# Half of the down-product adds moved from VectorE into PSUM, with ScalarE carrying the rows there and back

**Profiler page.** The page is one execution under the profiler, slowest core; times in us unless marked ns, Lnnn a source line. Parts: engine busy times, 40 slices in busy tenths (PEclk is TensorE's granted clock), DMA queues, the critical chain, the costliest instruction groups (busy, mean ns, idle before and its releaser), DMA issues.

```text
span 2658.7 us, 47276 instructions
## 1 busy us (share of the span) xinstructions
PE 2588.7 (97%) x18469; PEld 2276.9 (86%) x18469; DVE 1830.7 (69%) x3335; ACT 1221.3 (46%) x2267; POOL 28.0 (1%) x72
## 2 busy tenths in 40 slices
PE   8999999999999999789999999999999998999998
PEld 7878777777777777589999998999999998999997
DVE  4666776677667657587677677766666667777766
ACT  3435555655655656444243436424343345433444
POOL 1000000000000000000000000000000000000000
PEclk9999999999999999999999999999999999999999
DMA  9356444454544646543232325413121251322321
GB/s 312 102 155 176 143 128 139 123 167 114 167 124 131 207 159 211 201 138 113 72 113 78 100 79 166 155 48 96 48 88 56 72 186 52 94 66 80 96 88 56
DMA packets 372255, 325.67 MB, mean 122 GB/s; under 512 B 13985, under 2 KB 314130, under 8 KB 369986
## 3 DMA queue, kind: packets, MB, share of 16 engines
q1 hardware_dynamic: 371650, 322.63, 39.2%
q0 software_dynamic: 384, 0.02, 0.0%
HBM read 261.09 MB, written 61.51 MB: 121 GB/s over the span
## 4 chain that ended last, share of the span: by engine, by line
PE 53%; DVE 3%; ACT 1%; issue 0%; DMA 0%; DVEq 0%; ACTq 0%
PE down_ps L3363 8%; PE down_ps L3364 8%; PE down_ps L3365 8%; PE gate_ps L3368 3%; PE gate_ps L3370 3%; PE gate_ps L3369 3%; PE up_ps L3368 3%; PE up_ps L3369 3%; PE up_ps L3370 3%; PE down_ps L3370 1%; PE down_ps L3369 1%; PE down_ps L3368 1%; PE gate_ps L3363 1%; PE gate_ps L3365 1%; PE gate_ps L3364 1%; PE up_ps L3365 1%
## 5 line engine op out<-in xcount | busy, mean ns | idle before, releaser
L1679 PE MATMUL pr_p<-hT_hi_p,w_hi_p 128*128 128x512 f32 x992 | 419.5, 423 | 2.1 <-ACT w_in_sb L748 1.1
L1681 PE MATMUL pr_p<-hT_hi_p,w_lo_p 128*128 128x512 f32 x992 | 388.7, 392 | 0.0
L1680 PE MATMUL pr_p<-hT_lo_p,w_hi_p 128*128 128x512 f32 x992 | 388.5, 392 | 0.0
L3111 DVE TENSOR_TENSOR middle<-down_ps,middle 128x512 f32<-128x512 f32 x374 | 257.3, 690 | 162.2 <-PE down_ps L3365 160.3
L3363 PE MATMUL down_ps<-wd_hi,act_hi 128*128 128x512 f32 x748 | 291.5, 390 | 5.6 <-DVE act_lo L3099 5.6
L3364 PE MATMUL down_ps<-wd_lo,act_hi 128*128 128x512 f32 x748 | 291.5, 390 | 0.0
L3365 PE MATMUL down_ps<-wd_hi,act_lo 128*128 128x512 f32 x748 | 291.4, 390 | 0.0
L2947 DVE TENSOR_TENSOR w_ring<-w_in_sb,w_ring 128x512 fp32r<-128x512 f32 x264 | 181.5, 687 | 73.2 <-ACT w_ring L2659 71.3
L1679 PEld LDWEIGHTS pr_p<-hT_hi_p,w_hi_p 128*128 128x128 f32 x992 | 186.9, 188 | 42.1 <-issue 7.2
L1681 PEld LDWEIGHTS pr_p<-hT_hi_p,w_lo_p 128*128 128x128 f32 x992 | 186.6, 188 | 41.5
L1100 DVE TENSOR_TENSOR w_lo_p<-w_in_sb,w_hi_p 128x1024 fp32r<-128x1024 f32 x124 | 150.7, 1216 | 103.2 <-ACT w_hi_p L728 103.0
(11 more groups left out here) (485 smaller groups left out, 5570.3 us busy)
## 6 DMA issues: line engine op xcount, KB each, us to landing
w_in_sb<-in_w_in SPq DMA_DIRECT2D x100, 512.0 KB, 4.4
raws<-in_w_down SPq DMA_DIRECT2D x66, 512.0 KB, 3.7
w_in_sb<-in_w_gate SPq DMA_DIRECT2D x128, 256.0 KB, 3.1
w_in_sb<-in_w_up SPq DMA_DIRECT2D x128, 256.0 KB, 3.4
stream_tiles<-w_in_sb SPq DMA_DIRECT2D x96, 256.0 KB, 2.5
w_in_sb<-stream_tiles SPq DMA_DIRECT2D x16, 1280.0 KB, 7.6
w_in_sb<-mixed_tiles SPq DMA_DIRECT2D x29, 512.0 KB, 4.7
w_in_sb<-in_w_in SPq DMA_DIRECT2D x5, 2048.0 KB, 15.1
```

Source lines behind the costliest of these rows:

```text
L1679: pe.matmul(out, w_h, x_h, start=start, stop=False)
L1680: pe.matmul(out, w_h, x_l, start=False, stop=False)
L1681: return pe.matmul(out, w_l, x_h, start=False, stop=stop)
L3111: dve.tensor_tensor(part, half_ps[i % (2 * NH)], part, ALU.add).then_inc(half_added, 1)
```

**Old kernel.**

| | us |
|---|---|
| median of 3 runs | 2660.67 (2659.93 to 2666.83) |
| the profiled execution | 2660.4 |
| its span, first to last instruction | 2658.7 |
| TensorE busy | 2588.7 (97%) |
| VectorE busy | 1830.7 (69%) |
| ScalarE busy | 1221.3 (46%) |

**Task.**

```python
x = x + concat([y_a, y_b]) @ w_o            # for the last 5 tiles in this phase
h2 = rms_norm(x, norm2)
x = x + (silu(h2 @ w_gate) * (h2 @ w_up)) @ w_down     # 1024 -> 2816 -> 1024
y = rms_norm(x, final_norm)
```

**Modification.** For the halves of tiles 0, 2 and 4 of a group (`by_scalar`) the add goes. ScalarE copies the tile's columns from `acc` into the half's PSUM bank (`seed_half`), TensorE accumulates the 6 matmuls onto it (`onto` in place of `three`), and ScalarE copies the result back to `acc` (`keep_half`). VectorE adds the halves of the other tiles as before. `keep_tile` does keep and next seed for the two halves of a tile: behind keep i it seeds half i + 4, or the same tile half of the next block at the end. Two plain matmuls (`prime_halves`) ahead of block 0 and ahead of the last roles of block 22 write the two banks of `down_ps[0]`, so that later matmuls accumulate there. The semaphores `half_added`, `half_seeded` and `half_kept` are counted accordingly, and SP's list is the same.

```diff
+        def by_scalar(i):
+            return (i // NH) % 2 == 0
...
+            def seed_half(B, i):
+                gi, b = divmod(B, BLOCKS)
+                t, a = divmod(i, NH)
+                if i < NH and gi != 1:
+                    act_e.wait_ge(banks_primed, 2 if gi == LAST else 1)
+                if b == 0 and gi != LAST:
+                    act_e.wait_ge(x_loaded[t], 16 * (gi + 1))
+                if b == 0 and gi == LAST:
+                    act_e.wait_ge(wo_added, len(WO_ORDER))
+                if i >= 2 * NH:
+                    act_e.wait_ge(half_kept, kept_at(B, i - 2 * NH + 1))
+                elif B > 0:
+                    act_e.wait_ge(half_kept, kept_at(B, 0) - NH + i + 1)
+                act_e.activation(half_ps[i % (2 * NH)], acc[:, t, a * 512:(a + 1) * 512], ACT.Copy).then_inc(half_seeded, 1)
+            def keep_half(B, i):
+                t, a = divmod(i, NH)
+                act_e.wait_ge(half_done, half_at(B, i + 1))
+                act_e.activation(acc[:, t, a * 512:(a + 1) * 512], half_ps[i % (2 * NH)], ACT.Copy).then_inc(half_kept, 1)
+            def keep_tile(B, t):
+                for i in (NH * t, NH * t + 1):
+                    keep_half(B, i)
+                    if i + 2 * NH < halves_of(B):
+                        seed_half(B, i + 2 * NH)
+                    elif B % BLOCKS < BLOCKS - 1:
+                        seed_half(B + 1, i % NH)
             def y_factor(gi, t):
...
-                act_e.wait_ge(half_added, half_at(B, NH * (t + 1)))
+                if t % 2 == 0:
+                    act_e.wait_ge(half_kept, kept_at(B, NH * (t + 1)))
+                else:
+                    act_e.wait_ge(half_added, added_at(B, NH * (t + 1)))
...
                 out_hi(B, 2)
+                if b == 0:
+                    seed_half(B, 0)
+                    seed_half(B, 1)
                 if more and not late:
                     ring_hi(B + 1, 3)
                 gate12(B)
                 out_hi(B, 3)
                 if late:
                     for i in range(4):
                         ring_hi(B + 1, i)
                 if more:
                     ring_hi(B + 1, 4)
                 if b == BLOCKS - 1:
                     if wo_next:
                         split_quarter(0)
                         split_mixed(1)
                         split_mixed(2)
                     exp_and_ln()
                     for t in range(groups[gi][1]):
+                        if t == 0:
+                            keep_tile(B, 0)
+                        if t % 2 == 1 and t + 1 < groups[gi][1]:
+                            keep_tile(B, t + 1)
                         if switch and t == 1:
                             operand_hi(1, S3_T3)
                         if switch and t == 3:
                             operand_hi(1, A12_B21)
...
                         y_factor(gi, t)
...
+                else:
+                    for t in range(0, groups[gi][1], 2):
+                        keep_tile(B, t)
...
             def add_half(B, i):
...
+                if by_scalar(i):
+                    return
...
                 product(B, 3)
-                if not late:
-                    add_half(B, 0)
                 out_lo(B, 3)
                 if late:
-                    add_half(B, 0)
                     ring_lo(B + 1, 0)
-                add_half(B, 1)
-                if late:
                     ring_lo(B + 1, 1)
                     sum1(B + 1, 0)
...
-                if i >= 2 * NH:
-                    pe.wait_ge(half_added, half_at(B, i - 2 * NH + 1))
-                elif i < NH and B > 0:
-                    pe.wait_ge(half_added, half_at(B, 0))
+                if by_scalar(i):
+                    pe.wait_ge(half_seeded, kept_at(B, i + 1))
+                elif i >= 2 * NH:
+                    pe.wait_ge(half_added, added_at(B, i - 2 * NH + 1))
...
+                    last = onto(*parts) if by_scalar(i) else three(*parts, c == 0, c == PER - 1)
...
+            def prime_halves(n):
+                for i in range(NH):
+                    last = pe.matmul(half_ps[i], slot_hi(n)[:, 0], slot_hi(n).rearrange("p k i -> p (k i)"),
+                                     start=True, stop=True)
+                last.then_inc(banks_primed, 1)
             pe.wait_ge(ring_lo_ready, 1)
+            prime_halves(0)
...
+                    if B == BEFORE and i == ITEMS - 3:
+                        pe.wait_ge(h2_taken, last_n)
+                        pe.wait_ge(ring_lo_ready, ITEMS * B + i + 1)
+                        prime_halves(ITEMS * B + i)
```

More of the change, by code:

```diff
@@ L2364, in out_phase @@
         half_added = sem("half_added")
+        banks_primed = sem("banks_primed")
+        half_seeded = sem("half_seeded")
+        half_kept = sem("half_kept")
         x_loaded = [sem(f"x_loaded_b{t}") for t in range(GROUP)]
@@ L2451, in half_at, with kept_at, added_at @@
             return sum(halves_of(x) for x in range(B)) + i
+        def by_scalar(i):
+            return (i // NH) % 2 == 0
+        def kept_at(B, i):
+            return sum(by_scalar(x) for b_ in range(B) for x in range(halves_of(b_))) + sum(by_scalar(x) for x in range(i))
+        def added_at(B, i):
+            return half_at(B, i) - kept_at(B, i)
         def operand_at(gi, r):
@@ L2938, in _ @@
                         split_quarter(1)
+                else:
+                    for t in range(0, groups[gi][1], 2):
+                        keep_tile(B, t)
+                if b == BLOCKS - 1:
                     if switch:
@@ L3108, in add_half @@
                 if b > 0:
-                    dve.wait_ge(half_added, half_at(B - 1, i + 1))
+                    dve.wait_ge(half_added, added_at(B - 1, i + 1))
                 part = acc[:, t, a * 512:(a + 1) * 512]
@@ L3387, in one_product @@
                 if role == S1_T1 and B > 0:
-                    pe.wait_ge(half_added, half_at(B - 1, 4 * ((halves_of(B - 1) - 3) // 4) + 3 + side))
+                    pe.wait_ge(half_added, added_at(B - 1, 4 * ((halves_of(B - 1) - 3) // 4) + 3 + side))
                 if role == S2_T2:
@@ L3416, in down_half @@
                     pe.wait_ge(c12_ready, 2 * B + 2)
-                if i >= 2 * NH:
-                    pe.wait_ge(half_added, half_at(B, i - 2 * NH + 1))
-                elif i < NH and B > 0:
-                    pe.wait_ge(half_added, half_at(B, 0))
+                if by_scalar(i):
+                    pe.wait_ge(half_seeded, kept_at(B, i + 1))
+                elif i >= 2 * NH:
+                    pe.wait_ge(half_added, added_at(B, i - 2 * NH + 1))
                 for c in range(PER):
-                    last = three(half_ps[i % (2 * NH)], act_hi[:, c, t * P:(t + 1) * P], act_lo[:, c, t * P:(t + 1) * P],
-                                 wd_halves[0][:, a, c], wd_halves[1][:, a, c], c == 0, c == PER - 1)
+                    parts = (half_ps[i % (2 * NH)], act_hi[:, c, t * P:(t + 1) * P], act_lo[:, c, t * P:(t + 1) * P],
+                             wd_halves[0][:, a, c], wd_halves[1][:, a, c])
+                    last = onto(*parts) if by_scalar(i) else three(*parts, c == 0, c == PER - 1)
                 last.then_inc(half_done, 1)
@@ L3456, in output_projection @@
                 pe.wait_ge(setup_loaded, 32)
-                pe.wait_ge(half_added, half_at(BEFORE, 0) - 3)
+                pe.wait_ge(half_kept, kept_at(BEFORE, 0))
                 pe.transpose(down_ps[0][:, 0, 0:KC], norm2_in[:], ident[0:KC, 0:KC]).then_inc(norm2_turned, 1)
```

**Effect.** The edit cost 0.98% of the run time.

The changed kernel takes 2688.53 us (median of 4 runs, 2687.19 to 2693.25); the kernel before took 2662.19 us beside it. The ratio is 1.0098, 95% interval 1.0086 to 1.011: slower by 26 us. 2685 was forecast.

A forecast was written before the change was run, and what follows sets the result against it. TensorE, busy 97% of the span, was taken to bound the kernel. The profiled 2660.4 us plus 19.1 of new waits and 6 of lower clock gave 2685.5, forecast as 2685 us, range 2673 to 2697.

The forecast's parts named there:

- half 0 of block 0, seed waits for its rows: Block 0's first seed also waits for tile 0's rows; nothing taken, as no VectorE add waited for them.
- blocks 10 and 11: Half 4 and half 10 of block 10 wait behind ScalarE's copies and the late operand: 3.2 us, ends 0 and 4.5.
- block 21: Half 4 waits because ScalarE has w_o, mixer tiles and a table load ahead of keep 0: 2.9 us.
- the end: In the last block tile 4's keep stands ahead of y_factor(3), so the last products end later: 1.0 us.
- The late blocks: Blocks 0, 11 and 22: keep 0 stands behind the next block's ring_hi splits, so half 4 waits: 4.0 us each, 12.0 together.
- ScalarE's copies: Seeds and keeps, 128x512 copies with one end in PSUM, taken as 0.60 us each, ends 0.47 and 0.69.
- Rival 4: Steady blocks: ScalarE's copies are slow, above 1.36 us each; at 1.45, 30 us over 28 blocks: 2715; chance 0.05.
- The clock: Behind six new TensorE waits: three drops to the lower clock of 2 us each, 6 us; ends 0 and 17.
- Rival 2: Later TensorE waits behind block 0 take back 12.5 of the 14.1 us of blocks 0 to 21: 2667; chance 0.09.
- The priming: Two matmuls ahead of block 0 and two in block 22 cost nothing; uncovered 0.9 and 0.5 us.
- Rival 3: Faster: VectorE, 119 us lighter, is early where TensorE waits for act_lo and w_ring: 2647; chance 0.05.

The follow-up runs named there:

- e1_late: The change, but in blocks 0, 11 and 22 ScalarE does tile 0's keeps and seeds between the next block's second and third weight splits; 2670.45 us, ratio 1.0023.
- e8_wait: The kernel before, but in blocks 0, 11 and 22 TensorE waits ahead of half 4 for the next block's fifth weight split; 2679.20 us, ratio 1.0071.
- e5: The change, but VectorE adds all halves of blocks 10 and 21, and the last block's tile 4 keep stands behind tile 3's factor; 2682.84 us, ratio 1.0076.
- e6: The change in 27 blocks; in blocks 0, 10, 11, 21, 22 and 32 VectorE adds all halves as in the kernel before; 2663.11 us, ratio 1.0003.
- e2_fill: The change, plus 16 products without use on TensorE ahead of half 4 in blocks 0, 11 and 22; 2686.82 us, ratio 1.0085.
- e7: The change with the edits of e1_late and e5 together; 2662.75 us, ratio 1.0001.
- e4: The change, but VectorE adds all halves in blocks 0, 10, 11, 21, 22 and 32, plus a mistaken TensorE wait for all block 21 adds; 2668.78 us, ratio 1.0016.

**Why the prediction was right.**

Measured beside forecast, in us, from the starts of the same matmuls in the two profiled executions, whose spans differ by 26.8:

| step | forecast | measured |
|---|---|---|
| blocks 0, 11, 22, half 4 | 12.0 | 4.0 + 4.0 + 4.1 |
| half 0 of block 0, seed waits for its rows | 0 | 0.65 |
| block 10, a load of w_up takes delay back | 0 | -1.55 |
| blocks 10 and 11 | 3.2 | 1.4 + 1.9 - 0.2 = 3.1 |
| block 11, ring_lo(12) later | 0 | 2.4 |
| block 11, half 0's wait of 0.86 gone | 0 | -0.9 |
| block 21 | 2.9 | 2.9 |
| block 22, second priming and a longer wait | 0 | 0.46 + 0.69 |
| ahead of half 0 of block 0, and the end | 0 and 1.0 | 0.7 and 0.6 |
| clock, net | 6 | 5.7 |
| sum | 25.1 | 26.8 |

**The late blocks** held link by link. The predicted chain gave 3.9 from half 3 to half 4 and 4.0 with half 0's delay; the three waits were 3.82, 3.82 and 3.91 us, and half 4 came 3.98, 3.98 and 4.08 us later than its pitch. The largest miss in a link of block 0 is add 3, which began 0.19 us behind the moment at which TensorE wanted half 4, for 0.05. The rows of blocks 11 and 22, beside that of block 0 above:

```profile
1703.09 0.50 PE L3426 MATMUL down_ps<-wd_hi,act_hi 128*128 128x512 f32 x1 [3.82 <-ACT down_ps L2800]
...
2282.60 0.77 PE L3426 MATMUL down_ps<-wd_hi,act_hi 128*128 128x512 f32 x1 [3.91 <-ACT down_ps L2800]
```

e1_late undoes exactly this link, e8_wait makes it without the rest.

**Blocks 10, 11 and 21** came out at 3.1 and 2.9 for 3.2 and 2.9. In block 10 both waits are there with the predicted releasers, a seed ahead of half 4 (1.29 us) and an add ahead of half 10 (1.58). One sum on the way is off: eight copies of 0.60 and a factor of 1.62 behind 1636.87 give 1643.3, not the 1643.0 in the text. Measured, the operand's split began 6.2 us behind keep 0, for 6.1 in the text and 6.4 by its own terms, so the slip is small. e5 shows their share together with the end: 5.9 us for 7.1, its interval wide enough for both.

**ScalarE's copies** were taken as 0.60 us from a PSUM read of the same width, with 0.47 and 0.69 as ends; the seeds have a median of 602 ns. Rival 4 (slow copies) is out by that, and by e6.

**The clock** was the least known term: 6 us, between 0 and 17. Low stretches came behind half 4 of blocks 0, 11 and 22 (2.7, 1.7 and 2.7 us of work lost) and behind 1689.83 (1.7), and the stretches of before at 1662 and 2238 lost 1.7 and 1.2 less; the stretch of before behind 1148 (1.7) is gone as well, but the next wait, 2.40 us for 0.86, took that back. Over all runs the mean granted clock is 0.9895 for the change against 0.9913 and 0.992 for the kernel before in the two sets of runs, some 5 to 7 us of the span. The sum was right, in part by luck: the three drops at the late blocks are 7.0 us, and what makes 5.7 of them lies at waits that the forecast did not look at. Nor could a filled wait be credited with its own drop, as e2_fill shows. Of the six new waits three were followed by a low clock. The Trainium skill (TensorE: Matmul & The Clock Gate, Part 1) has the array fall to its lower level after idling. The trace agrees for the three longest, 3.82 to 3.91 us, and shows no fall behind those of 1.29, 1.58 and 2.63 us (1.00 behind 2162.68).

**What the prediction missed** cancels in part, and that is luck too. It took nothing for the rows of tile 0, for which seed 0 waits; the row names the load, 0.55 us of ScalarE's idling (in e1, e5 and e7, with the same order there, the rows had come, and TensorE's wait was 0.86 to 0.88 us as before):

```profile
1173.22 1.12 ACT L2800 ACTIVATE down_ps<-middle 128x512 f32<-128x512 f32 x2 [0.55 <-DMA middle<-row_tiles]
```

Rival 2 was true in one place: TensorE's wait for act_lo in block 10 was 3.01 us before and is 1.46, which took 1.55 back. Ahead of that act_lo stands a sum of weights, for which VectorE waited 1.73 us for a load of w_up before, and didn't wait now:

```profile
1627.56 0.69 DVE L2954 TENSOR_TENSOR raws<-w_in_sb 128x512 f32<-128x512 f32 x1 [1.73 <-DMA w_in_sb<-in_w_up]
```

```profile
1633.98 0.69 DVE L3015 TENSOR_TENSOR raws<-w_in_sb 128x512 f32<-128x512 f32 x1
```

The first row is of the kernel before, the second of the change. And the wait for ring_lo(12) in block 11 grew from 0.96 to 3.33 us. That is mostly a transfer of time: before, TensorE ran at 0.72 from 1662 and lost 1.7 us there; after, it ran at 1.00 and waited longer for the same half of w_down. The same holds behind 1689.83, where the low clock cost 1.3 us net of idling and half 0's wait of 0.86 went, and behind 2257, where 1.1 us of clock were won and then filled by the second priming and a longer wait (1.62 us for 0.95). The priming cost nothing, as forecast: ahead of the first one TensorE was 0.63 us later than before, 0.35 of that from code that didn't change, and behind the next wait 0.62.

**Rival 3** (VectorE's relief) fails in e6 and e7: what TensorE waits for on VectorE stands ahead of the adds in each block, as the text said.

**What to carry over.**

When work moves to an engine with spare time, its queue order can decide and not its load, as here: find what stands ahead of the new instruction and follow that back to who starts it. Here the copy's input was ready 6.6 us early and stood behind a split which waited, by way of VectorE, for TensorE's own last half, so that TensorE waited for itself. If the relieved work isn't waited for, as the earlier trace rows showed for the adds, the best that even a perfect order gives is the old time, and that is what e7 got.

**What the hardware showed that was not expected.**

- **A low clock ahead of a wait for a load cost nothing here.** In e4 TensorE reached the matmul at 1662.19 at the same time as the kernel before, but at a granted clock of 1.00 for 0.72 behind it. SyncE issued the load of the next half of w_down 1.2 us earlier (1671.09 for 1672.29), and yet ScalarE's split of it began at 1676.99 for 1676.58. What held the load isn't shown. TensorE waited 2.93 us for 0.96 and went on 0.40 us later than with the slow clock. These are the rows of that split, before and in e4:

```profile
1676.58 1.06 ACT L2667 ACTIVATE wd_hi<-raws 128x1024 fp32r<-128x1024 f32 x1 [6.56 <-DMA raws<-in_w_down]
```

```profile
1676.99 1.06 ACT L2684 ACTIVATE wd_hi<-raws 128x1024 fp32r<-128x1024 f32 x1 [8.17 <-DMA raws<-in_w_down]
```

- **The same wait is followed by a low clock in one execution and not in another.** The wait at half 4 of block 21, 2.63 us, was followed by 1.00 in the change and by 0.72 in e2_fill. The first half of the program, which no kernel here changes, varies likewise: TensorE's first matmul of the feed-forward started between 1129.8 and 1135.4 us in the ten profiled executions. The kernel before spread over 2659.18 to 2667.36 us in 21 runs with spans' mean clocks of 0.993 to 0.990, the slower runs mostly at the lower clocks, so its own spread goes largely with this. What decides it stays open.
